# Order of the first loads and splits, and five products less in the routing, in a decoder layer on one core

## The chip, the core and the metric

The kernel runs on one core of a Trainium2 chip. A core has five engines that run side by side and wait for each other by semaphores: TensorE (PE; PEld is its load of weights), VectorE (DVE), ScalarE (ACT), GpSimd (POOL) and SyncE (SP), which here only issues transfers. Sixteen DMA engines move the data. The metric is the device time of one execution in microseconds, the median of several.

## What is computed

One decoder layer on 256 tokens of width 2048 in float32: attention with two groups of heads, then a mixture of 16 experts of which each token uses two. Cut to what matters here:

```python
h = rmsnorm(x, attn_norm_g)                 # 256 x 2048
proj = h @ w_in                             # 2048 x 6152
# fox heads: softmax attention with a forget gate; moba heads: with a relative bias
fo = rmsnorm(fox_attention(...), fox_out_norm_g)
mo = rmsnorm(moba_attention(...), moba_out_norm_g)
x = x + concat(fo, mo) @ w_out              # 2048 x 2048
t = rmsnorm(x, ffn_norm_g)
group = argmax(t @ w_group_router + b)      # 1 of 4 groups
e_logits = (t @ w_expert_router + b)[group] # then 2 of its 4 experts
top_p, top_i = top_k(softmax(e_logits), 2)
hid = silu(t @ w_gate[e]) * (t @ w_up[e])   # all 16 experts: 2048 x 512 each
y = (hid * combine) @ w_down[e]             # 512 x 2048 each
out = rmsnorm(x + y, final_norm_g)
```

## The kernel before

**Weights in two parts.** A float32 product is made of three faster ones: each operand is split into a high part, rounded to the fast type, and a low part, what is left. ScalarE writes the high part (`high`, `high_block`, `high_hT`; an activation that copies, for the tokens with the norm's factor of each feature as its scale) and VectorE the low part (`low`, `low_block`, `low_hT`). TensorE then adds high x high, low x high and high x low into one bank.

**The input projection.** The weights come through a ring of six slots of 1 MB, each split in two halves, for which there are four split buffers. TensorE works through the slots in order. The first slot is loaded in four blocks of 512 columns (`ring[:, 0, ...]`, line 441, on SyncE's queue), so that work can begin before all of it is there. The tokens come transposed in parts (`xT`), the first part of two rows of 128 features by ScalarE's own queue (line 586), the table of factors (`small[:, 0:GAIN_COLS]`, 24 KB) on the same queue behind it (line 587). Three warm-up products on zeros run on TensorE before any data is there (line 1406).

**Order at the start.** The order is written out by hand. On ScalarE: wait for the factors, then tokens 0, block 0, tokens 1, block 1, block 2, block 3, tokens 2 and 3, and then halves. VectorE has the same order for the low parts. TensorE's `first_slot` takes block n with tokens n mod 2, and waits for the high parts of both, then for the low part of the tokens, then for the low part of the block.

**The middle.** Each of four groups of heads goes through twelve slots; attention for one group runs in the shadow of the next one's projection. Then sixteen slots of the output projection follow (`OUT_ORDER`). The last one, `last_slot`, is mixed with the transposes of the new activations (`new_xT`) and the router's products (`route`, `route_last`).

**The routing.** After the router's last four products (`route_last(1)`, 20 columns each) TensorE raises `routed_pe`. VectorE then ranks the logits, makes a mask of experts for each token, and raises `small_dve` to 7; TensorE forms the tokens' positions from the mask with products of 16 to 32 columns; VectorE makes the pick matrices from them; TensorE gathers the tokens of the first two experts (`first_gather`, line 1694), and the first expert product starts (line 1742). In between TensorE runs products by the identity whose result nobody reads, `keep_busy(n)` with n columns: one of 256 ahead of `route_last(1)`, three of 512 behind it, one of 64 behind the counts. A float32 product of this kind shows as two records.

**The expert weights.** SyncE issues them 1 MB at a time in the order of use, into 18 slots of a ring that also takes over space from the attention, and four places used once. The first are let go slot by slot as the output projection ends: `sp.wait_ge(halves_used, N_HALVES)` stands ahead of four of them, which `last_slot` releases. One more waits for `routed_pe`. All behind it wait for `moe_used`, which TensorE raises with the last product on a slot. The experts go in eight pairs; each pair has 24 loads.

Of the kernel before, what the change touches and what calls it, by code (L numbers as in the profile page):

```python
# [86 lines left out]
GAIN_COLS, LASTING, FIRST_COLS = COLS["gT"].stop, COLS["relT"].start, COLS["onehot"].stop  # L87
# [53 lines left out]
def layer(nc, x_in, xT_in, small_in, w_in, w_out, w_gate, w_up, w_down, g_final, out):  # L141
    ctx = ExitStack()
    with ctx:
        def sem(name):
            return ctx.enter_context(nc.semaphore(name))
# [3 lines left out]
        start, attention = ExitStack(), ExitStack()  # L149

        def sb(name, shape, dt=F32, until=ctx):
            return until.enter_context(nc.sbuf_tensor(name, shape, dt))
# [65 lines left out]
        small = sb("small", [P, C_N], F32, until_experts)  # L218
# [11 lines left out]
        def of(name, rows_=P):  # L230
            return small[0:rows_, COLS[name]]

        ident, tri, ones, strict = of("ident"), of("tri"), of("ones"), of("strict")
# [34 lines left out]
        bank = [ctx.enter_context(nc.psum_tensor(f"bank{i}", [P, 512], F32)) for i in range(8)]  # L268
# [3 lines left out]
        gains_loaded = sem("gains_loaded")  # L272
# [291 lines left out]
        def _(act):  # L564
# [9 lines left out]
            def high(h, n):  # L574
# [8 lines left out]
                    act.wait_ge(halves_used, done - SPLITS + 1)  # L583
                nc.scalar.activation(w_hi[:, n % SPLITS, :], ring[:, at, cols], ACT.Copy).then_inc(halves_hi, 1)  # L584

            act.dma_start(xT[:, 0:XT_PARTS[0][1], :], xT_in[:, 0:XT_PARTS[0][1], :]).then_inc(xT_in_s[0], 16)
            act.dma_start(small[:, 0:GAIN_COLS], small_in[:, 0:GAIN_COLS]).then_inc(gains_loaded, 16)
            act.wait_ge(lf_zero, 1)
            nc.scalar.activation(sd[:, :], lf[:, 0, FOX:FOX + 2], ACT.Copy)
            def high_block(n):  # L590

                act.wait_ge((*first_block_in, slot_in[0])[n], 16)
                half, cols = n // 2, slice(n % 2 * 512, (n % 2 + 1) * 512)
                nc.scalar.activation(w_hi[:, half, cols], ring[:, 0, n * 512:(n + 1) * 512], ACT.Copy).then_inc(blocks_hi, 1)

            act.wait_ge(gains_loaded, 16)
            def high_hT(k):
                for c, (k0, _) in enumerate(XT_PARTS):
                    if k == k0:
                        act.wait_ge(xT_in_s[c], 16)  # L600
                nc.scalar.activation(hT_hi[:, k, :], xT[:, k, :], ACT.Copy,
                                     scale=gT[:, k:k + 1]).then_inc(hT_hi_ready, 1)

            for k in range(2):
                high_hT(k)
                high_block(k)
            for n in range(2, 4):
                high_block(n)
            for k in range(2, 4):
                high_hT(k)  # L610
# [261 lines left out]
        def _(dve):  # L872
# [40 lines left out]
            def low_block(n):  # L913

                dve.wait_ge(blocks_hi, n + 1)
                half, cols = n // 2, slice(n % 2 * 512, (n % 2 + 1) * 512)
                nc.vector.tensor_tensor(w_lo[:, half, cols], ring[:, 0, n * 512:(n + 1) * 512],
                                        w_hi[:, half, cols].bitcast(F32),
                                        ALU.subtract).then_inc((blocks_split, halves_split)[n % 2], 1)

            def low_hT(k):
                dve.wait_ge(hT_hi_ready, k + 1)
                nc.vector.scalar_tensor_tensor(out=hT_lo[:, k, :], in0=xT[:, k, :], scalar=gT[:, k:k + 1],
                                               in1=hT_hi[:, k, :].bitcast(F32), op0=ALU.mult,
                                               op1=ALU.subtract).then_inc(hT_ready, 1)

            for k in range(2):
                low_hT(k)
                low_block(k)
            for n in range(2, 4):  # L930
                low_block(n)
            for k in range(2, 4):
                low_hT(k)
# [429 lines left out]
        def _(pe):  # L1363
# [41 lines left out]
            for _ in range(WARM_UPS):  # L1405
                nc.tensor.matmul(bank[6][:, :], sqs[:, 0, 0:P], sqs[:, :, :].rearrange("p o t -> p (o t)"), start=True,
                                 stop=True)
# [105 lines left out]
            for s in range(SLOTS_QKV):  # L1513
                period(0, s, False)
                if s == 3:
                    pe.wait_ge(first_loaded, 16)
                    nc.tensor.matmul(bank[7][0:HEADS, 0:384], of("relT", BUCKETS + 1), of("onehot", BUCKETS + 1),
                                     start=True, stop=True).then_inc(small_pe, 1)
# [9 lines left out]
                if s == 8:  # L1528
# [8 lines left out]
                                     stop=True).then_inc(small_pe, 1)  # L1537
# [14 lines left out]
            def new_xT(cb, halves=range(HALF)):  # L1552
                for half in halves:

                    if cb == 3:
                        pe.wait_ge(last_x_begun, half + 1)
                    else:
                        pe.wait_ge(x_added, 2 * cb + 2)
                    for k in range(4 * cb, 4 * cb + 4):
                        if k == 14:  # L1560
                            pe.wait_ge(x_added, 7 + half)
                        at = k % 2 * T + half * P
                        to = LAST_XT_BANK[half] if cb == 3 else XT_BANK[cb]
                        last = nc.tensor.transpose(bank[to + k % 4 // 2][:, at:at + P],
                                                   x_rows(half, k), ident)
                        if k % 2 and (half or cb == 3):
                            last.then_inc(xt_full, 1)
# [4 lines left out]
                pe.wait_ge(wsmall_ready, 2)  # L1572
                return narrow_product(bank[4], newT, wr, NG + NE, range(4 * cb, 4 * cb + 4), 0, KD - 5)

            def keep_busy(n):

                nc.tensor.matmul(bank[4][:, 0:n], ident, small[:, 0:n], start=True, stop=True)

            def last_slot(dst):

                first = 2 * (SLOTS_OUT - 1)
                for half in range(HALF):
                    for part in range(2):
                        pe.wait_ge(halves_split, 2 * SLOTS_QKV * HEAD_GROUPS + first + part + 1)
                        for kk in range(2):
                            k = KD - 4 + 2 * part + kk
                            last = split_product(bank[dst + half][:, :], (oT_hi, oT_lo), (w_hi, w_lo), k,
                                                 slice(half * P, (half + 1) * P),
                                                 lambda w, kk=kk, part=part: w[:, (first + part) % SPLITS,
                                                                               kk * 512:(kk + 1) * 512],  # L1590
                                                 False, k == KD - 1)
                        if half == 1 and part == 0:
                            pe.wait_ge(parts_moved, 1)
                            add_quarters(bank[5], router_parts, NG + NE, stop=False)
                            new_xT(3, (0,))
                    if half == 0:
                        last.then_inc(last_half_full, 1)
                        route(2).then_inc(parts_ready, 1)
                last.then_inc(halves_used, 2)
# [46 lines left out]

            route_last(0)
            new_xT(3, (1,))
            keep_busy(256)
            route_last(1).then_inc(routed_pe, 1)  # L1650
            for _ in range(3):
                keep_busy(512)

            pe.wait_ge(small_dve, 7)
            masks = mask[:, :, :].rearrange("p h e -> p (h e)")
# [5 lines left out]
            for half in range(HALF):  # L1661
                last = nc.tensor.matmul(bank[2][:, 0:NE], ones, mask[:, half, :], start=half == 0, stop=half == 1)
            last.then_inc(routed_pe, 1)
            keep_busy(64)


            def scatter(dst, half, cb, u=1):
# [175 lines left out]
```

## Time and profile before

| | us |
|---|---|
| median of 3 runs | 866.75 |
| lowest, highest | 866.47, 868.29 |
| the profiled execution | 866.65 |
| its span, first to last instruction | 864.8 |
| busy in it: TensorE | 843.9 (98%) |
| VectorE | 359.3 (42%) |
| ScalarE | 280.4 (32%) |
| GpSimd | 42.6 (5%) |
| bytes moved | 281.45 MB, mean 325 GB/s |

The profile is of one execution, and the durations below are from it. Busy says nothing of an engine's pace, and what one engine's idle time costs is to be read from who waits for it. `PEclk` is the clock that TensorE was granted, as a share of 2.4 GHz.

### The profile page before, as it was taken

What the parts mean: (1) busy time and instruction counts of PE and PEld (TensorE: products, weight loads), DVE (VectorE), ACT (ScalarE), POOL (GpSimd) and SP (SyncE); (2) the same over time, 40 slices, a digit from 0 to 9 for tenths busy, and PEclk for the clock granted to TensorE, in tenths of its full rate; (3) what the DMA queues carried; (4) which work ended last, traced back from release to release, by engine and by line L of the source; (5) the groups of instructions that cost most, each with busy time, mean ns of one, the idle gap of its engine ahead of it and who ended that gap; (6) DMA issues with size and microseconds to landing.
All of it is one profiled execution on the core that took longest, in us unless ns stands there. A gap on an engine that the chain in (4) does not pass through costs nothing.

```text
span 864.8 us, 10860 instructions
## 1 busy us (share of the span) xinstructions
PE 843.9 (98%) x4156; PEld 526.6 (61%) x4156; DVE 359.3 (42%) x613; ACT 280.4 (32%) x425; POOL 42.6 (5%) x47
## 2 busy tenths in 40 slices
PE   9999999999999999999999999999999999999894
PEld 6788888888888888887443444444444444444332
DVE  6455764556566467655221230412304113041135
ACT  6564554564454455443014110111101111011014
POOL 0102030012002001000000000000000000000002
PEclk9999999999999999999999999999999999999997
DMA  9995656457445677957999999999999999999994
GB/s 334 387 335 200 195 172 219 162 177 236 152 147 193 194 280 266 336 189 283 413 421 421 423 421 420 421 422 420 421 421 421 422 421 420 422 421 421 421 419 153
DMA packets 66651, 281.45 MB, mean 325 GB/s; under 512 B 4880, under 2 KB 4912, under 8 KB 42160
## 3 DMA queue, kind: packets, MB, share of 16 engines
q1 hardware_dynamic: 65104, 276.33, 82.0%
q0 software_dynamic: 1216, 4.24, 1.5%
q8 instruction: 30, 0.49, 0.2%
q10 hardware_dynamic: 288, 0.29, 0.1%
q14 instruction: 13, 0.11, 0.0%
HBM read 278.70 MB, written 2.14 MB: 325 GB/s over the span
## 4 chain that ended last, share of the span: by engine, by line
PE 87%; DMA 10%; DVE 1%; ACT 1%; issue 1%; DVEq 0%; ACTq 0%; SPq 0%
PE bank L1742 21%; PE bank L1371 13%; PE bank L1373 13%; PE bank L1372 13%; PE bank L1792 11%; PE bank L1709 6%; DMA early_b<-in_w_down 3%; DMA late_slot<-in_w_down 3%; DMA ring<-in_w_gate 3%; PE bank L1670 1%; PE bank L1422 1%; PE bank L1671 1%; PE bank L1454 1%; PE bank L1431 1%; PE bank L1509 1%
## 5 line engine op out<-in xcount | busy, mean ns | idle before, releaser
L909 DVE TENSOR_TENSOR w_lo<-ring,w_hi 128x1024 fp32r<-128x1024 f32 x126 | 161.7, 1287 | 112.4 <-ACT w_hi L584 111.7
L584 ACT ACTIVATE w_hi<-ring 128x1024 fp32r<-128x1024 f32 x126 | 131.9, 1058 | 111.5 <-PE bank L1373 101.0
L1371 PE MATMUL bank<-w_hi,hT_hi 128*128 128x512 f32 x368 | 146.0, 397 | 0.0
L1373 PE MATMUL bank<-w_hi,hT_lo 128*128 128x512 f32 x368 | 143.5, 390 | 0.0
L1372 PE MATMUL bank<-w_lo,hT_hi 128*128 128x512 f32 x368 | 143.3, 389 | 0.0
L1742 PE MATMUL bank<-ring,xeT 128*64 128x512 f32 x352 | 99.9, 596 | 0.7 <-DMA ring<-in_w_gate 0.7
L1250 DVE TENSOR_TENSOR xeT<-bank,small 128x512 f32<-128x512 f32 x31 | 21.5, 692 | 173.4 <-PE bank L1709 173.4
L755 ACT ACT_TABLE_LOAD x8 | 10.3, 1283 | 215.7 <-PE bank L1742 215.7
L1373 PEld LDWEIGHTS bank<-w_hi,hT_lo 128*128 128x128 f32 x368 | 69.1, 188 | 14.8
L1371 PEld LDWEIGHTS bank<-w_hi,hT_hi 128*128 128x128 f32 x368 | 69.1, 188 | 14.1 <-issue 0.4
L1372 PEld LDWEIGHTS bank<-w_lo,hT_hi 128*128 128x128 f32 x368 | 69.2, 188 | 13.7
L1742 PE MATMUL bank<-extra,xeT 128*64 128x512 f32 x232 | 75.2, 596 | 1.4 <-DMA extra<-in_w_gate 1.4
L1742 PE MATMUL bank<-early_a,xeT 128*64 128x512 f32 x232 | 74.9, 596 | 0.0
L1709 PEld LDWEIGHTS bank<-picks,x 128*128 128x128 f32 x496 | 57.2, 192 | 20.3 <-issue 20.3
L1709 PE MATMUL bank<-picks,x 128*128 128x128 f32 x496 | 62.0, 280 | 0.0
L1304 DVE TENSOR_TENSOR y_lo<-bank,y_hi 128x512 fp32r<-128x512 f32 x32 | 22.1, 692 | 91.2 <-ACT y_hi L766 91.1
L1742 PEld LDWEIGHTS bank<-ring,xeT 128*64 128x64 f32 x352 | 30.4, 137 | 46.6 <-issue 45.6
L766 ACT ACTIVATE y_hi<-bank 128x512 fp32r<-128x512 f32 x32 | 19.1, 598 | 102.4 <-PE bank L1792 102.4
L1371 PE MATMUL bank<-w_hi,oT_hi 128*128 128x512 f32 x128 | 51.2, 400 | 0.3 <-DVE x L1067 0.3
L1742 PE MATMUL bank<-early_b,xeT 128*64 128x512 f32 x112 | 50.3, 595 | 0.9 <-DMA ring<-in_w_gate 0.9
L1373 PE MATMUL bank<-w_hi,oT_lo 128*128 128x512 f32 x128 | 50.0, 390 | 0.0
L1372 PE MATMUL bank<-w_lo,oT_hi 128*128 128x512 f32 x128 | 49.9, 389 | 0.0
(225 smaller groups left out, 1019.4 us busy)
## 6 DMA issues: line engine op xcount, KB each, us to landing
ring<-in_w_in SPq DMA_DIRECT2D x40, 1024.0 KB, 5.1
ring<-in_w_up SPq DMA_DIRECT2D x22, 1024.0 KB, 19.2
ring<-in_w_gate SPq DMA_DIRECT2D x22, 1024.0 KB, 19.0
ring<-in_w_out SPq DMA_DIRECT2D x16, 1024.0 KB, 5.1
early_a<-in_w_gate SPq DMA_DIRECT2D x16, 1024.0 KB, 17.2
ring<-in_w_down SPq DMA_DIRECT2D x16, 1024.0 KB, 22.1
extra<-in_w_gate SPq DMA_DIRECT2D x15, 1024.0 KB, 21.3
early_a<-in_w_down SPq DMA_DIRECT2D x15, 1024.0 KB, 23.5
```

The source lines that it names most:

```text
L584: nc.scalar.activation(w_hi[:, n % SPLITS, :], ring[:, at, cols], ACT.Copy).then_inc(halves_hi, 1)
L755: nc.scalar.activation(sg[:, :], bank[0][:, :], ACT.Silu).then_inc(gate_read, 1)
L766: nc.scalar.activation(y_hi[:, cb * 512:(cb + 1) * 512], bank[2 + cb][:, :], ACT.Copy).then_inc(y_moved_act, 1)
L909: ins = nc.vector.tensor_tensor(w_lo[:, n % SPLITS, :], ring[:, at, cols], w_hi[:, n % SPLITS, :].bitcast(F32), ALU.subtract)
L1250: nc.vector.tensor_tensor(xeT[:, 4 * c:4 * c + 4, :], bank[GATHER_BANKS[c]][:, :].rearrange("p (k s) -> p k s", k=4), gT[:, 2 * KD + 4 * c ...
L1304: nc.vector.tensor_tensor(y_lo[:, cols], bank[2 + cb][:, :], y_hi[:, cols].bitcast(F32), ALU.subtract).then_inc(y_moved_dve, 1)
L1371: nc.tensor.matmul(dst, hi, rhs_of(rhs[0]), start=first, stop=False)
L1372: nc.tensor.matmul(dst, hi, rhs_of(rhs[1]), start=False, stop=False)
L1373: return nc.tensor.matmul(dst, lo, rhs_of(rhs[0]), start=False, stop=last)
L1709: last = nc.tensor.matmul(bank[GATHER_BANKS[c]][:, k * P:(k + 1) * P], x_rows(half, kd), pickD[:, half, :], start=(half == 0), stop=(half ...
L1742: last = nc.tensor.matmul(bank[m][e * CAP:(e + 1) * CAP, :], xeT[:, kd, e * CAP:(e + 1) * CAP], s[e][:, k * 512:(k + 1) * 512], start=(kd ...
L1792: last = nc.tensor.matmul(bank[2 + cb][e * CAP:(e + 1) * CAP, :], hidT[:, k, e * CAP:(e + 1) * CAP], s[e][:, cb * 512:(cb + 1) * 512], sta ...
```

## The change

ScalarE issues the factors ahead of the first tokens. It splits block 0 before it waits for the factors, then tokens 0 and 1, then blocks 1 to 3. VectorE has the same new order. The five `keep_busy` products are gone; the warm-up products stay.

```diff
+            act.dma_start(small[:, 0:GAIN_COLS], small_in[:, 0:GAIN_COLS]).then_inc(gains_loaded, 16)
             act.dma_start(xT[:, 0:XT_PARTS[0][1], :], xT_in[:, 0:XT_PARTS[0][1], :]).then_inc(xT_in_s[0], 16)
-            act.dma_start(small[:, 0:GAIN_COLS], small_in[:, 0:GAIN_COLS]).then_inc(gains_loaded, 16)
...
-            act.wait_ge(gains_loaded, 16)
             def high_hT(k):
...
+            high_block(0)
+            act.wait_ge(gains_loaded, 16)
             for k in range(2):
                 high_hT(k)
-                high_block(k)
-            for n in range(2, 4):
+            for n in range(1, 4):
                 high_block(n)
...
+            low_block(0)
             for k in range(2):
                 low_hT(k)
-                low_block(k)
-            for n in range(2, 4):
+            for n in range(1, 4):
                 low_block(n)
...
-            def keep_busy(n):
-
-                nc.tensor.matmul(bank[4][:, 0:n], ident, small[:, 0:n], start=True, stop=True)
-
...
             route_last(0)
             new_xT(3, (1,))
-            keep_busy(256)
             route_last(1).then_inc(routed_pe, 1)
-            for _ in range(3):
-                keep_busy(512)
 
             pe.wait_ge(small_dve, 7)
...
             last.then_inc(routed_pe, 1)
-            keep_busy(64)
```

## Rows read from the trace of the kernel before

**Rows 1.** The page's chain that ended last, shares of the span by line.

```profile
PE bank L1742 21%; PE bank L1371 13%; PE bank L1373 13%; PE bank L1372 13%; PE bank L1792 11%; PE bank L1709 6%; DMA early_b<-in_w_down 3%; DMA late_slot<-in_w_down 3%; DMA ring<-in_w_gate 3%; PE bank L1670 1%; PE bank L1422 1%; PE bank L1671 1%; PE bank L1454 1%; PE bank L1431 1%; PE bank L1509 1%
```

**Rows 2.** Windows: from:to, length, busy us (x instructions) per engine, clock, DMA share, GB/s.

```profile
7.00:320.00 313.00, 313.00 (x1489) 259.78 (x1490) 185.10 (x269) 168.19 (x253) 33.77 (x32) 1.00 0.66 223
...
402.00:403.00 1.00, 1.00 (x9) 0.85 (x8) 1.00 (x2) 0.25 (x1) 0.00 (x0) 1.00 0.00 0
...
415.00:419.00 4.00, 4.00 (x28) 2.45 (x29) 0.69 (x1) 0.00 (x0) 0.00 (x0) 1.00 0.96 350
...
550.00:650.00 100.00, 100.00 (x517) 44.54 (x518) 24.33 (x47) 10.69 (x16) 0.00 (x0) 1.00 1.01 421
```

**Rows 3.** Timeline of SyncE's queue, 400 to 430: start, us, engine, line, what.

```profile
401.98 0.33 SPq L477 DMA_DIRECT2D first_gate<-in_w_gate  x1
...
414.91 0.33 SPq L477 DMA_DIRECT2D first_gate<-in_w_down  x1
```

**Rows 4.** Timeline of the first 8.5 us.

```profile
0.75 1.82 SPq L441 DMA_DIRECT2D ring<-in_w_in  x4
...
1.02 0.40 ACTq L586 DMA_DIRECT2D xT<-in_xT  x1
...
1.41 4.73 PE L1406 MATMUL bank<-sqs 128*128 128x512 f32 x6 [1.41 <-POOL sqs L818]
...
1.45 0.45 ACTq L587 DMA_DIRECT2D small<-in_small  x1
...
5.68 0.51 ACT L601 ACTIVATE hT_hi<-xT,small 128x256 fp32r<-128x256 f32 x1 [2.26 <-DMA small<-in_small]
...
6.10 0.61 ACT L594 ACTIVATE w_hi<-ring 128x512 fp32r<-128x512 f32 x1
...
6.85 0.70 PE L1489 MATMUL bank<-w_hi,hT_hi 128*128 128x512 f32 x2 [0.71 <-ACT w_hi L594]
```

**Rows 5.** DMA issues at the start: count, KB each, us from issue to landing.

```profile
ring<-in_w_in SPq DMA_DIRECT2D x1, 256.0 KB, 3.5
...
xT<-in_xT ACTq DMA_DIRECT2D x1, 256.0 KB, 3.8
...
small<-in_small ACTq DMA_DIRECT2D x1, 24.0 KB, 4.2
```

**Rows 6.** Timeline, VectorE at 15 us and TensorE at 17.8.

```profile
15.01 1.23 DVE L909 TENSOR_TENSOR w_lo<-ring,w_hi 128x1024 fp32r<-128x1024 f32 x1 [0.63 <-ACT w_hi L584]
...
17.84 0.39 PE L1371 MATMUL bank<-w_hi,hT_hi 128*128 128x512 f32 x1
```

**Rows 7.** Timeline of the routing; last row is of the chain of waits.

```profile
404.33 1.04 PE L1642 MATMUL bank<-small,heads_rows 128*128 128x20 f32 x8 [0.24 <-DVE heads_rows L1107]
...
405.21 2.82 PE L1577 MATMUL bank<-small 128*128 128x512 f32 x6
...
407.27 0.19 DVE L1194 TENSOR_TENSOR mask<-rt 128x32 f32<-128x32 f32 x1
...
407.87 0.30 PE L1657 MATMUL bank<-mask,small 128*128 128x32 f32 x2
...
408.68 0.41 PE L1577 MATMUL bank<-small 128*128 128x64 f32 x2
...
409.25 2.05 PE L1694 MATMUL bank<-picks,x 128*128 128x128 f32 x16
...
411.30 3.58 PE bank L1742 x16
```

**Rows 8.** TensorE's last product, and a window after it.

```profile
852.48 0.39 PE L1671 MATMUL bank<-y_lo,pickT_odd 128*128 128x512 f32 x1
...
855.00:856.00 1.00, 0.00 (x0) 0.00 (x0) 0.77 (x5) 1.00 (x3) 0.90 (x1) 0.58 0.06 16
```

**Rows 9.** Products of two lines: x count, duration ns min/median/max, first to last start.

```profile
L1406 PE MATMUL bank<-sqs x6: 593/1057/1219, 1.4 to 5.5; 128*128 128x512 f32 x6
...
L1577 PE MATMUL bank<-small x6: 592/593/676, 405.2 to 407.4; 128*128 128x512 f32 x6
```


## The prediction

> **What bounds the kernel now.** I read the page's chain of waits first, then the table by windows, and only then the engine rows of the two places that the diff touches. TensorE is named in most of the chain, but near its end the chain runs through three weight loads of 3% of the span each, 26 to 28 us [rows 1]. The windows say why: from 550 to 650 us the DMA engines are busy all the time at 421 GB/s, and no faster stretch is seen anywhere [rows 2]. So there are two halves. From 7 to 320 us TensorE has no idle time at all, the DMA only 66% of its time [rows 2]: that half ends sooner by what its first product starts sooner. The second half is a stream of expert weights that ends when its bytes are through. The stream begins at 401.98, when the projection's last products have released slots (the DMA stands at 0 GB/s in 402 to 403); one more load is let go by the routing in between, and the next one at 414.91 by the first expert product [rows 2, 3]. That last one comes a little late: from 415 to 419 the rate is 350 GB/s where 421 is the level, (421 - 350) / 421 x 4 = 0.67 us of transfer lost [rows 2]. Whatever moves the issue at 414.91 against the one at 401.98 therefore moves the end: later at full price, earlier up to those 0.67 us.
>
> **Part one, the start.** ScalarE issues the tokens at 1.02 and the factors at 1.45; they land 3.8 and 4.2 us later, at 4.82 and 5.65 [rows 4, 5]. The first activation waits for the later one and starts at 5.68; the split of weight block 0 is behind it and ends at 6.71; the first product starts at 6.85, which is 0.14 after its last operand [rows 4]. Block 0, the first of the four loads issued from 0.75 on, had landed long before, at 0.75 + 3.5 = 4.25 [rows 4, 5]. After the change ScalarE splits block 0 first, 4.27 to 4.88 (0.61 us), under cover of the wait for tokens and factors. The activation of tokens 0 starts when both have landed. Early end: the tokens, issued second at 1.45, still need 3.8 us, 5.25. Late end: the same two loads with the same bytes are through when they are now, 5.65. From there 0.51 us of activation and 0.14 to the product give 5.90 or 6.30. But TensorE is in its warm-up products until 1.41 + 4.73 = 6.14 [rows 4], so the early end is cut to about 6.15. The gain is 0.55 to 0.70 us; I take 0.6, since the late end is the present landing of the pair and needs no luck. Outside of both ends: the tokens could be as late as 1.45 + 4.2 plus what the factors take ahead of them; if the 0.85 us between the two landings were all added again, the gain is 0 or slightly negative (-0.2).
> The Trainium skill ("DMA: Bandwidth & Descriptors", section "Queues, rings and completion order") says that on each DMA engine the descriptors of one queue are consumed in the order of the ring. By that the small packets of the factors stand ahead of the tokens, and the tokens land no sooner than about 5.65: the sum would be by the late end, 0.55 us instead of 0.6. That the two landings above come in the order of issue agrees with it.
>
> Does the 0.6 us stay? After its first start TensorE takes some 1.4 us on each of the four blocks, ScalarE needs 0.61 for one and 0.5 for a row of tokens: it stays ahead, and blocks 1 to 3 keep their order. VectorE has the low part of block 0 done before the first activation is. A later wait for a transfer that the shift could run into is the third slot, whose low part VectorE ends at 15.01 + 1.23 = 16.24 while its first product starts at 17.84 [rows 6]: 1.6 us of cover against a shift of 0.6. TensorE idles nowhere in 7 to 320 [rows 2], so no wait for a transfer is there to swallow it, and I carry the whole 0.6 to the issue at 401.98. The other queues are not moved past anything: SP's list is the same, GpSimd waits for the factors and then for a table that lands far later.
>
> **Part two, the routing.** Five products go. The 256-column one lies in TensorE's wait for a copy, which lasts until 404.33: nothing. The three of 512 columns run from 405.21 to 408.03 beside VectorE's ranking chain. VectorE has the mask at 407.27 + 0.19 = 407.46, and the product that reads it starts at 407.87, behind the fillers [rows 7]. Without them it starts at some 407.55, 0.1 us after its operand as elsewhere: 0.32 us gained, all of it on the path (counts, positions, picks, gather, first expert product). The bounds are 0 (the load of weights takes up the difference) and 0.4. The 64-column one is over at 409.09 and the gather starts at 409.25 on the picks: nothing. So 0.3 us in the issue at 414.91, inside the 0.67 us that the stream can win there.
>
> **What the fillers cover.** They also keep TensorE at work. The granted clock is 1.00 everywhere from 7 us to the end of the experts [rows 2], 2.4 GHz. It is at its lower level, 1.2 GHz, twice. At the end the last product is over at 852.48 + 0.39 = 852.87; the mean of 855 to 856 is 0.58, that is, 0.16 us at 1.00 and the rest at 0.50, so the clock fell at 855.16, 2.3 us after [rows 8]. At the start I go by durations, which tell the level where a record of the clock may be missing: six records of the warm-up of 512 columns take 4.73 us, 0.79 each, while six of the same form take 2.82, 0.47 each, at 405 [rows 4, 7]; the longest of the first is 1219 ns and the shortest, the last one, 593, which is the duration of the second kind [rows 9]. So work at the lower level lasted from 1.41 to about 5.3, 3.9 us, before the clock rose.
> Without fillers TensorE ends the router's products at 405.37, and then has nothing until 407.55, eight products of 16 or 32 columns, and nothing again until the gather at about 408.93 [rows 7]. That is 3.6 us with hardly a column in it, where the end of the kernel fell after 2.3, and before it lie only 20-column products and transposes since 401.95. I take it that the clock falls. As late as at the end it falls at 407.7; 3.9 us at the lower level reach to 411.6; needed work lies in them from 408.93, 2.7 us at half the pace, so 1.35 us are lost in gather and first products, and some 0.15 on the small ones before. I take 1.5. Both ends: the fall comes late or the return early, 0.7; the climb begins only with the gather, and all 3.9 us lie on needed work, 1.95. With the clock held the price is 0.
> The Trainium skill ("TensorE: Matmul & The Clock Gate", section "Part 1: The HAM clock gate (the "warmup" mystery)") has the throttled clock as the default state that activity releases and idleness brings back, and its section "Part 4: PE-mode transpose" says that transposes do not count as busy in the same way. By that rule the stretch without fillers is emptier still than TensorE's rows look, and the sum is the one with the fall; with a clock that held it would be 1.5 us lower. The drop at the end of the kernel agrees with the first; no row here shows the second.
>
> **The sum.** Start -0.6; mask product -0.3; lower clock +1.5: the issue at 401.98 comes 0.6 earlier, the issue at 414.91 later than now by 1.5 - 0.3 - 0.6 = 0.6, and as the stream is already dry there, the end moves by +0.6. After that point there are three loads at once and each pair frees slots faster than the 24 MB are read, so nothing more is added. The profiled execution took 866.65 us (its span 864.8 and 1.85 around it), the median is 866.75: forecast 866.75 + 0.6 = 867.3 (rounded down with the start's early end).
>
> **Rivals.**
> 1. The clock holds. For it: 3.3 us of 20-column products and transposes, 401.9 to 405.2, did not bring it down before, although a filler of 256 columns is in them. Against it: the fall 2.3 us after the last product at the end. Then only the two gains are left: -0.6 - 0.3 = -0.9, 865.8.
> 2. The other side: the clock falls and is slow to return, because the gather's 128-column products and their gaps do not bring it back. It is decided at one place, the first expert product. If gather (2.05 us) and product (3.58 us) both run wholly at half the pace [rows 7], the issue at 414.91 is 5.6 us late, less 0.9: +4.7, 871.4. It counts as slower from a lower-clock price of 2.6 us on, that is, if the lower level covers 5.3 us of needed work. For it: the gather is the work that has to bring the clock back, and products of that size are not seen at the lower level anywhere. Against it: the start needed only 3.9 us.
> 3. The start gives nothing: the tokens, now second in the queue and behind small packets, land at 5.65 + 0.85. Then -0.3 + 1.5 = +1.2, 868.0. For it: the factors, 24 KB, landed 0.85 us after 256 KB of tokens, so they are not cheap. Against it: their issue is 0.43 earlier and the sum of bytes the same.
> 4. More gain than the sum has. The start is capped at 0.7 by the warm-up and the stream at 0.67; only an effect that no row names could make it 1.8.
>
> **How the numbers follow.** The forecast 0.50; rival 1, 0.27; rival 2, 0.12; rival 3, 0.07; rival 4, 0.04. About 0.2% (1.7 us) is what a measurement of this kernel tells from no change. The forecast's own range is 866.4 to 867.9 (lower-clock price 0.7 to 1.95, start 0.55 to 0.7, rounded outward). The range for 8 in 10 takes in rival 1 down to 865.3 and the lower part of rival 2: 865.3 to 869.2. Faster by over 0.2% is rival 4 and strays around rival 1: 0.07. Slower is rival 2 above its point, and the upper strays of 3: 0.16. The rest, 0.77, is no change.
>
> **What would show it.** Start: first product at 6.15 to 6.3 and split of block 0 before 5; if it is later than 6.6, the tokens' landing was mis-sized. Carry: the issue that stands at 401.98 comes at 401.3 to 401.5. Mask product: starts 0.1 us after VectorE's mask. Clock: a window of the stretch between the router's products and the first expert product with a granted clock of 0.50, and gather products farther apart than 0.13 us; if it reads 1.00 all through, the third step is wrong and the time is 865.8. Stream: the GB/s just after the first expert product's issue fall below 350, and stand at 421 after; if the end does not move with that issue, my reading of the second half is wrong.

## The result, and the profile after

The change made the kernel slower by 0.26%: median 869.31 us (869.03 to 870.05, 8 runs) against 866.74 (866.47 to 868.29, 8 runs), ratio 1.0026 with a 95% interval of 1.0017 to 1.0036. That is +2.6 us where +0.6 was forecast, and 0.1 above the top of the range. Executions in the same, fast state are compared throughout, and one of the kernel before that took 3076 us is left out. The profiled execution took 869.04 us, its span 867.2, which is 2.4 more than the 864.8 of before; all differences in this section are between these two executions. The ratios here and below are taken over all executions with their interval, and need not equal the quotient of the two medians.

The start, in the timeline of the changed kernel (start, us, engine, line, what; in brackets idle time and what ended it), to be laid beside [rows 4]:

```profile
1.04 0.43 ACTq L586 DMA_DIRECT2D small<-in_small  x1
...
1.41 5.49 PE L1406 MATMUL bank<-sqs 128*128 128x512 f32 x6 [1.41 <-POOL sqs L818]
1.51 0.45 ACTq L587 DMA_DIRECT2D xT<-in_xT  x1
...
3.65 0.63 ACT L594 ACTIVATE w_hi<-ring 128x512 fp32r<-128x512 f32 x1 [0.17 <-DMA ring<-in_w_in]
...
6.64 0.91 ACT L600 ACTIVATE hT_hi<-xT,small 128x256 fp32r<-128x256 f32 x2 [2.36 <-DMA xT<-in_xT]
...
7.20 0.86 PE L1489 MATMUL bank<-w_hi,hT_hi 128*128 128x512 f32 x2 [0.31 <-ACT hT_hi L600]
```

And the landings, by DMA issues of the same stretch (KB each, us from issue to landing), beside [rows 5]:

```profile
xT<-in_xT ACTq DMA_DIRECT2D x1, 256.0 KB, 5.0
...
small<-in_small ACTq DMA_DIRECT2D x1, 24.0 KB, 2.8
```

Block 0 is split at 3.65 as meant. But the tokens, issued 0.49 later than before, took 5.0 us in place of 3.8 and landed at 6.51. ScalarE then stood idle for 2.36 us on them, and the first product came at 7.20, 0.35 later than the 6.85 of before, not 0.6 earlier. A further 0.17 is lost within the first block: the first product on block 1 starts at 8.82 against 8.31.

The routing in the changed kernel's timeline, beside [rows 7]:

```profile
404.84 1.04 PE L1638 MATMUL bank<-small,heads_rows 128*128 128x20 f32 x8 [0.68 <-DVE heads_rows L1107]
...
407.78 0.19 DVE L1194 TENSOR_TENSOR mask<-rt 128x32 f32<-128x32 f32 x1
...
408.03 0.63 PE L1650 MATMUL bank<-mask,small 128*128 128x32 f32 x2 [2.15 <-DVE mask L1194]
...
409.92 3.78 PE L1686 MATMUL bank<-picks,x 128*128 128x128 f32 x16
```

TensorE now waits for the mask (idle from 405.88 to 408.03) and begins 0.06 after it ends, against 0.41 before: 0.35 gained. Then the gather takes 3.78 us in place of 2.05. The windows of the changed kernel say why (from:to, length, busy us and instructions of TensorE, its weight loads, VectorE, ScalarE, GpSimd, then clock, DMA share, GB/s):

```profile
404.00:406.00 2.00, 1.20 (x10) 0.97 (x8) 1.54 (x9) 1.34 (x4) 0.00 (x0) 1.00 0.83 328
406.00:408.00 2.00, 0.00 (x0) 0.00 (x0) 1.79 (x12) 0.45 (x1) 0.00 (x0) 0.71 0.94 385
408.00:413.00 5.00, 4.97 (x22) 4.86 (x23) 1.88 (x8) 1.52 (x2) 0.00 (x0) 0.50 1.00 406
413.00:414.00 1.00, 1.00 (x6) 0.61 (x6) 0.26 (x1) 0.00 (x0) 0.00 (x0) 0.66 1.03 434
414.00:415.00 1.00, 1.00 (x8) 0.30 (x6) 0.87 (x6) 0.00 (x0) 0.00 (x0) 1.00 1.00 418
...
417.00:418.00 1.00, 1.00 (x9) 0.78 (x8) 0.06 (x1) 0.00 (x0) 0.00 (x0) 1.00 0.14 57
418.00:419.00 1.00, 1.00 (x11) 1.00 (x10) 0.00 (x0) 0.00 (x0) 0.00 (x0) 1.00 1.08 164
```

A mean of 0.71 over 406 to 408 is 0.84 us at 1.00 and the rest at 0.50: the granted clock fell from 2.4 to 1.2 GHz at 406.84, 0.96 us after the last router product. By 0.66 in the window of 413 it rose at 413.68. From 417 to 418 the DMA engines have run dry (57 GB/s, busy share 0.14); from 418 on they are busy again, at first with 164 GB/s, on the loads that SyncE issues from 417.32 on. SyncE's queue of the changed kernel, beside [rows 3]:

```profile
402.50 0.33 SPq L477 DMA_DIRECT2D first_gate<-in_w_gate  x1
...
417.32 0.33 SPq L477 DMA_DIRECT2D first_gate<-in_w_down  x1
```

So the whole difference of 2.4 us is there at 417 us: the first issue is 0.52 later (the start, of which more below), and from the one to the other it is 14.82 us where it was 12.93, +1.89 (the routing). The second part falls into 0.35 gained at the mask, +0.51 from the mask product to the gather (1.89 against 1.38), and +1.74 from the gather to the second issue (7.40 against 5.66 from [rows 3] and [rows 7]). The first expert product divides these 1.74. Before:

```profile
411.23 0.64 PE L1742 MATMUL bank<-first_gate,xeT 128*64 128x512 f32 x1
```

After:

```profile
413.63 0.66 PE L1734 MATMUL bank<-first_gate,xeT 128*64 128x512 f32 x1
```

From the gather's start to it are 3.71 in place of 1.98; from it to the second issue 3.69 in place of 3.68. All of the 1.74 is in the gather; the first expert product starts as the clock comes back. The lower clock thus costs 2.25 us.

The fall is not one of the profiled execution alone. The mean granted clock over a whole execution is 0.989 to 0.991 in all eight executions of the changed kernel, and 0.993 to 0.996 in all 94 executions of the kernel before that were taken beside the experiments.

### The profile page after: what moved, and what is told of

The parts are those of the page before. It is cut to its first block, busy times and chain, and to the rows that moved or that the text cites. A ratio compares the mean times of both kernels' runs of the same rounds, so it can differ in the third digit from the quotient of the medians.

```text
span 867.2 us, 10840 instructions
## 1 busy us (share of the span) xinstructions
PE 844.6 (97%) x4146; PEld 528.0 (61%) x4146; DVE 359.6 (41%) x613; ACT 280.3 (32%) x425; POOL 42.7 (5%) x47
## 4 chain that ended last, share of the span: by engine, by line
PE 89%; DMA 7%; DVE 2%; issue 1%; ACT 1%; DVEq 0%; ACTq 0%
PE bank L1734 23%; PE bank L1371 13%; PE bank L1373 13%; PE bank L1372 13%; PE bank L1784 12%; PE bank L1701 6%; DMA early_b<-in_w_down 3%; DMA ring<-in_w_gate 3%; PE bank L1662 1%; PE bank L1663 1%; PE bank L1422 1%; PE bank L1454 1%; PE bank L1431 1%; PE bank L1509 1%; DMA xT<-in_xT 1%
```

## The experiments

Two issues of SyncE are the gauge of every run: that of `first_gate` with `in_w_gate` (401.98 before, below "first issue") and that with `in_w_down` (414.91, "second issue"). Each kernel is the kernel before with the edit shown; medians stand beside those of the kernel before, taken on the same chip.

**Five products out, start as before.**

```diff
-            keep_busy(256)
...
-            for _ in range(3):
-                keep_busy(512)
...
-            keep_busy(64)
```

> The kernel before with the five products that nobody reads taken out; the start as before. Theory: the two parts of the change add up, and the fillers' part is worth +1.9 us (mask product 0.35 sooner, lower clock 2.25 dearer), the start's +0.5. Then 868.6 here, the issue by SyncE that stood at 401.98 stays within 0.1 of it, the one at 414.91 comes at 416.8, the clock reads 0.50 somewhere in 406 to 414. Rival, the whole +2.4 us are the clock's and the start costs nothing: 869.1. Rival, the clock falls only together with the later start: 866.4.

Median 868.54 against 866.64; ratio 1.0021 (1.0008 to 1.0033). First issue 402.10, second 416.81: 14.71 between them, +1.78. The clock is 0.50 up to 413, by the window of this kernel:

```profile
408.00:413.00 5.00, 5.00 (x24) 4.89 (x23) 1.60 (x6) 1.46 (x2) 0.00 (x0) 0.50 1.01 419
```

The mean clock is 0.989 to 0.992 in all seven executions, so the fall is in each of them. By the medians (+1.9 of +2.6) the products are about three quarters of the loss.

**The new start alone,** with all five products kept (the start of the change's diff).

> The change's start (factors issued first, block 0 split first) with all fillers kept. Theory: tokens land at about 6.5 instead of 4.8, the first product starts at about 7.2, SyncE's issue at 402.5 instead of 401.98, clock 1.00 to the end of the experts, and the time is 867.2 (+0.5). Rival, the start costs nothing at the end: 866.7.

Median 867.38; ratio 1.0004 (0.9995 to 1.0013). The interval takes in no change; it leaves out the forecast gain of 0.6 us, a ratio of 0.9993. In the trace the tokens took 4.8 us, the first product came at 6.99 and the first issue at 402.24; from there to the second it was 12.91, as before. Against the one trace of the kernel before this start is at +0.26, and at +0.52 in the changed kernel. But the old start varies by as much: see the table "The start in all traces" below. So a loss at the start is not shown, only that the gain did not come. Of the 0.26 between the two traces of the new start 0.21 is there at the first product, as the tokens landed that much earlier here. The warm-up products vary too: 4.28 us here, 4.73 before, and 5.49 in the changed kernel and also in the run ahead of this one, whose start is that of before.

**Tokens first, block 0 split first:** the queue's order stays as before, only the splits move.

```diff
             act.dma_start(xT[:, 0:XT_PARTS[0][1], :], ...)
             act.dma_start(small[:, 0:GAIN_COLS], ...)
...
-            act.wait_ge(gains_loaded, 16)
...
+            high_block(0)
+            act.wait_ge(gains_loaded, 16)
             for k in range(2):
                 high_hT(k)
-                high_block(k)
-            for n in range(2, 4):
+            for n in range(1, 4):
                 high_block(n)
```

VectorE has the same order.

> Tokens issued first as before, block 0 split ahead of the wait for the factors; all fillers kept. If the loss at the start came from the order of the two loads, tokens land at 4.8 and factors at 5.65 as before, the first product starts at 6.2 to 6.35, and the time is 866.2 (-0.5). If it came from the new order of the splits, the first product is at 6.9 or later and the time 867.2.

Median 866.41; ratio 0.9997 (0.9988 to 1.0006). The timeline of this kernel's start and of TensorE around 28 us:

```profile
1.06 0.43 ACTq L586 DMA_DIRECT2D xT<-in_xT  x1
...
5.73 0.91 ACT L600 ACTIVATE hT_hi<-xT,small 128x256 fp32r<-128x256 f32 x2 [1.07 <-DMA small<-in_small]
...
6.29 0.73 PE L1489 MATMUL bank<-w_hi,hT_hi 128*128 128x512 f32 x2 [0.57 <-ACT hT_hi L600]
...
28.34 0.81 PE L1517 MATMUL bank<-small 33*16 33x384 f32 x2
29.28 1.29 PE L1392 MATMUL bank<-xT,small 128*32 128x256 f32 x20
```

The same two lines at 28 us in the kernel before:

```profile
28.81 0.81 PE L1517 MATMUL bank<-small 33*16 33x384 f32 x2
29.55 0.85 PE L1392 MATMUL bank<-xT,small 128*32 128x256 f32 x12
```

The first product is 0.56 us earlier than in the trace of before, about the gain that I had forecast for the change. But the first issue is only 0.24 earlier, at 401.74. At line 1517 the lead is still 0.47; at line 1392, the narrow products of the forget gates, it is 0.27. They read the last part of the tokens, issued at 16.18 and landed 12.8 us later, at 29.0. The lead of the start reaches the second half only where the tokens' last load allows it. The end did not show it: the interval takes in no change.

**Tokens alone on ScalarE's queue, but later:** at 1.38, the factors behind the blocks on SyncE's; block 0 split first, all five products kept.

```diff
-            act.dma_start(xT[:, 0:XT_PARTS[0][1], :], ...)
-            act.dma_start(small[:, 0:GAIN_COLS], ...)
+            act.wait_ge(sq_added, 1)
+            act.dma_start(xT[:, 0:XT_PARTS[0][1], :], ...)
...
+            sp.dma_start(small[:, 0:GAIN_COLS], ...)
             xT_load(1)
```

> ScalarE issues the first tokens at about 1.5 us, the moment at which the changed kernel does, but with no factors ahead of them on its queue: they go on SyncE's queue behind the four blocks. Block 0 is split first, fillers kept. What is read is the landing of the first tokens. If the small packets ahead of them on the same queue delayed them (3.8 us became 5.0), they land here within 3.8 us, before 5.4. If the later issue did, in competition with SyncE's loads, they land 4.8 to 5.1 us after it, at 6.3 or later. The factors land late and the time is 867 to 868.

Landings in this kernel:

```profile
xT<-in_xT ACTq DMA_DIRECT2D x1, 256.0 KB, 4.6
...
small<-in_small SPq DMA_DIRECT2D x1, 24.0 KB, 4.9
```

Tokens issued at 1.02 land at 4.82 (before), at 1.38 with nothing ahead of them at 5.98, at 1.51 behind the factors at 6.51 (6.32 in the run with the start alone). The first step is 0.36 later in and 1.16 later out with no factors in the way, and the 4.6 us lie above the 3.4 to 4.0 of all traces with tokens issued at 1.02 to 1.06. The second step, 0.13 in and 0.53 out (0.34 in the other trace), has a slope in the same region. So most of the delay is there without the factors ahead, and no share of their packets can be told apart from it. SyncE issues four blocks in the same two microseconds; that these are what a later issue runs into is argued, not shown, and the later issue has one trace. The late factors cost this kernel its own start: first product 8.14, the second issue at 416.31, the profiled execution 868.02. Its median is 869.53, ratio 1.0032 (1.0021 to 1.0043); why the other executions are later than the profiled one is open.

**Shorter fillers:** is it the width or the presence that holds the clock?

```diff
-            keep_busy(256)
...
-            for _ in range(3):
-                keep_busy(512)
+            for n_cols in (432, 432, 432):
+                keep_busy(n_cols)
...
-            keep_busy(64)
```

> The start as before; of the fillers only the three behind the router's products stay, at 432 columns instead of 512, so that they end before VectorE has the mask. Theory: the clock stays at 1.00 and the mask's product starts 0.35 us sooner, the issue at 414.91 comes 0.3 sooner, and the stream gives that on: 866.4 (-0.3). Rival, the 256- or 64-column filler is needed for the clock: a reading of 0.50 in 406 to 414 and 868 to 868.6.

Median 866.84; ratio 0.9997 (0.9988 to 1.0006). Two of the eleven executions stand at 868.3 and 868.5, and the profiled one is the first of them. Windows of that execution:

```profile
404.00:405.00 1.00, 0.33 (x4) 0.36 (x4) 0.70 (x4) 0.34 (x2) 0.00 (x0) 1.00 0.74 303
405.00:406.00 1.00, 1.00 (x8) 1.00 (x8) 0.81 (x5) 1.00 (x1) 0.00 (x0) 0.64 1.00 426
406.00:408.00 2.00, 2.00 (x3) 0.96 (x4) 1.78 (x12) 0.29 (x1) 0.00 (x0) 0.50 0.98 414
408.00:409.00 1.00, 1.00 (x3) 0.53 (x2) 0.16 (x1) 0.78 (x2) 0.00 (x0) 0.65 1.07 442
```

The clock fell at 405.28, in the router's own products, before any of the three fillers had begun; the fillers then ran at half the pace (3.85 us for the three) and held up the mask product until 409.50. The clock was back at 408.7, so from here the rest ran at 1.00, and the time between the issues was 14.19. Without any filler the fall is there in every execution of two kernels; with these three it is shown for this one. How many of the others had it is open, as the time alone does not tell: of the 94 executions of the kernel before, with all its fillers, 12 stand at 868.3 or more.

**The 256-column filler kept, three of 432, none of 64.**

> The start as before. The filler of 256 columns ahead of the router's last products stays, the three of 512 are cut to 432, the one of 64 goes. Theory: it is the 256-column one that kept the clock from falling in some executions of the kernel with three short fillers only; so every execution here holds 2.4 GHz, the mask's product starts 0.35 us sooner, 866.4, and no execution is above 867.5 by more than the kernel before has. Rival, the 64-column one was it, or the shorter fillers are: some executions at 868 and over.

Median 866.62 against 866.72; ratio 0.9998 (0.9989 to 1.0007), with three of eleven executions at 867.6 to 867.8. In the profiled one the clock is 1.00 throughout and the issues are 12.66 apart, 0.27 less than before: the fillers over the mask were longer than needed, and that much of the mask product's 0.35 can be had with the clock held. The end did not show it. The expectation that no execution would stand high was missed, and the profiled one, 867.57, is one of the three: an execution can be late with the clock at 1.00, and that the 256-column filler is what prevents the fall is not shown.

**2 us of fillers in the path of the routing:** `keep_busy(512)` three times in place of `keep_busy(64)`.

> The kernel before with three 512-column fillers in place of the 64-column one: 2.0 us more of TensorE ahead of the gather, at full clock. Theory, the stream of expert weights runs dry there and every delay of the first expert product's end moves the end: +2.0 us, 868.7, SyncE's issue at 416.9, the clock 1.00. Rival, the changed kernel lost its time in some other way than by this delay: less than +0.5 here.

Median 868.66; ratio 1.0022 (1.0012 to 1.0033). The issues are 14.90 apart, +1.97, at a clock of 1.00. Window of this kernel:

```profile
415.00:419.00 4.00, 4.00 (x28) 2.33 (x24) 1.70 (x10) 0.00 (x0) 0.00 (x0) 1.00 0.57 186
```

By the medians the end moved by 1.9 us, and in the trace it is 2.1 later with the second issue 2.3 later, after a stretch in which the DMA engines run dry as in the changed kernel. So a delay of the second issue costs about as much with the clock held as with the clock low.

**2 us of fillers in the first expert pair,** behind the second issue.

```diff
                     product(0, j)
+                    if at_once and j == 1:
+                        for _ in range(5):
+                            nc.tensor.matmul(bank[4][:, 0:240], ident, small[:, 0:240], start=True, stop=True)
```

> The kernel before with five more products of 240 columns, 2.0 us, ten us later: in the first pair, ahead of its third gather. Theory: there the stream is some ten loads ahead, and the same delay costs nothing at the end: 866.7, within 0.3. Rival, TensorE's time is worth the same everywhere: +2.0, 868.7.

Median 868.13; ratio 1.0015 (1.0006 to 1.0024). My expectation was missed. A window of this kernel:

```profile
470.00:480.00 10.00, 10.00 (x59) 4.95 (x59) 0.76 (x2) 4.14 (x5) 0.00 (x0) 1.00 0.95 356
```

The same window of the kernel before:

```profile
470.00:480.00 10.00, 10.00 (x56) 4.50 (x54) 0.69 (x1) 1.56 (x2) 0.00 (x0) 1.00 1.01 416
```

The delay, 2.3 us from 424.38 on, does not hurt where it stands but some 45 us later, where SyncE's issues come 2.6 us later (459.01 for one that came at 456.42) and the stream runs short: 60 GB/s less for 10 us are 1.4 us of transfer at 421. With the windows on both sides (406 against 423 ahead of it, 414 against 424 behind it) it is 2.1 us; the end stands 1.4 further behind the second issue.

**The same delay in the fifth pair.**

> The same five products of 240 columns, 2.0 us, as in the delay of the first pair, but in the fifth pair. In the first pair they cost 1.4 us, and the stream fell to 356 GB/s from 470 to 480. Theory: only the first pair has no spare loads under way; by the fifth, TensorE (54.4 us a pair) has run some 20 us ahead of the stream (59.8 us a pair), so 0 at the end, 866.7, within 0.3. Rival, TensorE's time counts in every pair: +1.4 to +2.0.

Median 867.13 against 866.8; ratio 1.0001 (0.9992 to 1.001). There, 2.3 us of added products (638.81 on) cost nothing that can be measured. The fifth pair has the spare that the first has not.

**Factors on SyncE's queue behind block 0, tokens first on ScalarE's,** block 0 split first.

```diff
-            act.dma_start(small[:, 0:GAIN_COLS], ...)
...
+                if n == 1:
+                    sp.dma_start(small[:, 0:GAIN_COLS], ...)
```

> Tokens first and alone on ScalarE's queue; the factors on SyncE's queue behind block 0, issued at about 1.2; block 0 split first; fillers kept. If what counts for a load at the start is how early it is issued, the factors land before 5.2 and the tokens at 4.7 to 5.0, and the first product starts when the warm-up ends, 5.7 to 6.2: 866.0 to 866.3. If SyncE's queue is the slower place, the factors land at 6 and nothing is gained: 866.7 or more, since blocks 1 to 3 are 0.45 later too.

Median 866.82; ratio 1.0001 (0.9992 to 1.001), so the expected 866.0 to 866.3 was missed. The profiled execution (877.22) ran at a clock of 0.95 all along, so I take only landings and waits from it. Tokens landed after 3.4 us, factors after 3.4, and the first activation could start at 4.62, a microsecond before that of the kernel before. The list of TensorE's waits of this kernel, 5 to 60 us (us in total, times, longest):

```profile
PE bank L1393 <- DMA xT<-in_xT: 1.2, 1, 1.2
```

The lead met the tokens' last load, as in the run with tokens first, where it was smaller.

**Tokens first, and their last load ahead of slot 5's.**

```diff
             shared_load(4)
+            xT_load(4)
             shared_load(5)
-            xT_load(4)
```

> Tokens first, block 0 split first, fillers kept, and on SyncE's queue the last part of the tokens ahead of the load of slot 5. In the run with tokens first the first product was 0.56 us sooner, but the issue at the projection's end only 0.24: the narrow products of the forget gate waited for the last tokens' landing at 29.1. Theory: with that load earlier the wait is gone and the whole 0.5 arrives, SyncE's issue at 401.4 to 401.5, 866.1. Rival, slot 5 lands later and TensorE waits there instead: no better than 866.4.

Median 867.2 against 866.8; ratio 1.0 (0.9991 to 1.0009). Line 1392 now follows line 1517 after 0.74, as before the change, and starts at 29.10; the first issue comes at 401.63, 0.35 earlier than before where 0.5 was expected. So the wait was the tokens' load. But in the profiled execution (867.69) the clock fell although all five fillers are in place:

```profile
404.00:406.00 2.00, 2.00 (x10) 1.48 (x11) 1.54 (x10) 1.56 (x2) 0.00 (x0) 0.68 1.00 422
406.00:408.00 2.00, 2.00 (x4) 0.97 (x3) 1.30 (x8) 0.51 (x2) 0.00 (x0) 0.50 1.02 426
408.00:410.00 2.00, 2.00 (x11) 1.22 (x11) 0.21 (x2) 1.01 (x1) 0.00 (x0) 0.97 0.99 406
```

Five of its eleven executions stand at 867.4 to 868.3 and six at 866.0 to 867.2. That the upper ones are those with a fallen clock is shown for the profiled one only; the mean clock does not separate them (0.994 in the four slowest, and also in one at 866.03).

**Both together:** this start, the 256-column filler and three of 432.

> Tokens first, block 0 split first, last tokens earlier, the 256-column filler kept, the three of 512 cut to 432, the one of 64 gone. Each gain is separate by the theory: start -0.5, mask product -0.3; the clock 1.00 in most executions: 865.8 to 866.0. Rival, the stream's limit behind 415 takes the mask product's gain: 866.1.

Median 866.69 against 866.8; ratio 0.9997 (0.9988 to 1.0006). The profiled execution (867.77, the slowest of the eleven) has the issues at 401.73 and 414.38, the second 0.53 earlier than before, and still ends 1.2 later.

**What the end does with the issue.** From the second issue to the end of the span, by the profiled executions:

| kernel | second issue | span | difference |
|---|---|---|---|
| before | 414.91 | 864.8 | 449.9 |
| after | 417.32 | 867.2 | 449.9 |
| five products out | 416.81 | 866.5 | 449.7 |
| start alone | 415.15 | 864.9 | 449.8 |
| tokens first | 414.65 | 864.5 | 449.9 |
| tokens alone, later | 416.31 | 866.2 | 449.9 |
| three of 432 | 416.52 | 866.5 | 450.0 |
| last tokens earlier | 416.23 | 865.9 | 449.7 |
| delay in the routing | 417.23 | 866.9 | 449.7 |
| delay in the fifth pair | 415.15 | 865.3 | 450.2 |
| 256 and three of 432 | 415.22 | 865.8 | 450.6 |
| delay in the first pair | 415.47 | 866.8 | 451.3 |
| both together | 414.38 | 866.0 | 451.6 |

Nine of thirteen agree within 0.3 us, over a spread of 2.7 us in the issue. Tokens first is among them: its second issue and its end are both 0.3 earlier, which its median does not tell from no change. The delay in the first pair is explained by its windows; that in the fifth pair is 0.3 off. The two kernels with the fillers of 256 and three of 432 are 0.7 and 1.7 off, and no window shows a lower rate in them. The traces narrow it down. The last load of weights in the chain of waits (issued, us to landing), before:

```profile
813.55 28.08 DMA early_b<-in_w_down
```

In the kernel with both together:

```profile
814.11 28.72 DMA early_b<-in_w_down
```

By 835.00 this kernel has moved 274.87 MB and the kernel before 274.77: its stream as a whole is 0.2 us ahead. Yet this load lands at 842.83 against 841.63, the 1.2 us that its end is later. So here the loss is not in the rate of the stream but in when single loads of it are complete; why that is stays open, and with it whether an earlier second issue can be turned into time.

**The start in all traces.** First activation on the tokens, first product, first issue; the kernel on a low clock is left out.

| kernel | activation | product | issue |
|---|---|---|---|
| old start: before | 5.68 | 6.85 | 401.98 |
| five products out | 5.60 | 6.78 | 402.10 |
| three of 432 | 6.04 | 7.21 | 402.33 |
| 256 and three of 432 | 6.27 | 7.44 | 402.56 |
| delay in the routing | 6.03 | 7.20 | 402.33 |
| delay in the first pair | 6.24 | 7.41 | 402.56 |
| delay in the fifth pair | 5.88 | 7.05 | 402.24 |
| new start: after | 6.64 | 7.20 | 402.50 |
| start alone | 6.43 | 6.99 | 402.24 |
| tokens first | 5.73 | 6.29 | 401.74 |
| last tokens earlier | 5.75 | 6.31 | 401.63 |
| both together | 5.89 | 6.46 | 401.73 |
| tokens alone, later | 7.58 | 8.14 | 403.39 |

The old start has means of 5.96, 7.13 and 402.30, the new one of 6.54, 7.10 and 402.37. So the pair of loads is through 0.6 us later in the new start, and that takes all that the early split of block 0 gives. The trace of the kernel before has the earliest first issue of its seven. With the tokens first and block 0 split first, all three traces are ahead of all seven.

## Why the prediction was right or wrong

**What bounds the kernel: right.** The end moved by 2.4 with the second issue, the ends of seven further kernels stand as far behind theirs, and a delay made at a clock of 1.00 cost about the same. The rate just after it fell below 350 GB/s as named (57 and 164 in the windows from 417 to 419).

**The start, −0.6: the gain did not come.** The step that failed is the landing of the tokens. I gave them 5.25 (the old duration moved) to 5.65 (the pair is through when it is now). They landed at 6.51, and at 6.32 with the start alone. Both ends rest on durations of one trace with the tokens issued at 1.02, and a later issue stretches them: 0.36 us later in is 1.16 later out, even with no factors ahead of them. That one trace was also an early one: the first activation stands at 5.68 in it and at 5.60 to 6.27 in the seven traces of the old start, a spread as wide as the gain. The words "if the 0.85 us between the two landings were all added again" named the place (6.50) but gave it a chance of 0.07, and by the run with the tokens alone the reason given, the small packets, is not what most of the delay comes from. The rule of the Trainium skill ("DMA: Bandwidth & Descriptors", "Queues, rings and completion order") that one queue's descriptors are consumed in order agrees with the trace, factors 3.84 and tokens 6.51; the estimate of 5.65 that I had hung on it missed by 0.9, as most of the delay is there with nothing ahead of the tokens in their queue.

**The whole 0.6 carried to the first issue: wrong too, though the change did not get to test it.** I argued that TensorE idles nowhere in 7 to 320, so no wait for a transfer is there to swallow a gain, and named the third slot as the tightest later wait. An engine without idle time shows only that its operands came in time, not by how much. The tokens' last load landed at 29.0 and its reader started at 29.28, 0.3 behind it; against the 29.55 of before that leaves 0.27 of the lead, and the other 0.2 of 0.47 was lost.

**The mask product, −0.3: right,** 0.35, and it starts 0.06 after its operand.

**The lower clock: right as a mechanism, mis-sized as a term.** This is the other term that failed. Taken 1.5 with an upper bound of 1.95, measured 2.25. Two sizes in it were off in one direction. I let the clock fall 2.3 us after the last product, as at the kernel's end [rows 8]; it fell after 0.96, behind 20-column products and transposes rather than behind wide products. And I took its return after 3.9 us of work, from the start; here it stayed low for 6.8 us, 5.65 of them from the mask product on. The bound of 1.95 let only 3.9 us of needed work be slow, which was itself the measured value of one other place and no bound. Rival 2, a slow return, lies on this side, but the place that was to decide it, the first expert product, ran at full pace (3.69 against 3.68), and its price of 5.6 did not come.

**"After that point nothing more is added": not so in general.** The delay in the first pair shows that it has no spare. For this change it made no difference, since its whole delay lies ahead of the second issue.

Between the two profiled executions the misses add up: the start +0.5 instead of −0.6 is 1.1, the clock 0.75; against the forecast of +0.6 that gives +2.4, the span's difference. Of the 1.1 only the missing gain of 0.6 is shown; the other 0.5 stands against one early trace of the old start, and the ratio of the start alone, 1.0004, is not clear of 1. The direction named, a little slower, was in part luck: it came from a sum in which a loss was sized too small and a gain was no gain. A slowdown of over 0.2%, which is what came, had a chance of 0.16.

## What to carry to other kernels

Before swapping two small loads at the head of a kernel, read how the duration from issue to landing changes with the moment of issue, and how far it spreads over several traces. A gain of 0.6 us cannot be read off one trace where the old start alone spreads by 0.6. Move the compute order first (tokens first, block split first) and leave the urgent load at the head of its queue. Products whose result nobody reads may be what holds the clock for the products behind them: price them by the low clock over all needed work until it is seen to return, not by their own place. A gain at the head has to be followed past each later load that it now meets, and full occupation of an engine says nothing about the spare of its loads: that is read as landing against the start of the reader.

## What the hardware showed that I had not expected

- The landing of the same 256 KB at the head of the kernel: 3.4 to 4.0 us when issued at 1.02 to 1.06 (eleven traces), 4.6 at 1.38 (one), 4.8 and 5.0 at 1.51 and 1.52, beside SyncE's loads.
- The granted clock fell while TensorE still ran 20-column products (at 405.28 with three fillers to come), and in one execution with all five fillers in place (at 404.7, by the 0.68 of 404 to 406). With fillers back to back it was back after 3.4 us (405.28 to 408.7, and 404.7 to 408.1); in the two kernels without fillers, with the idle time, the small products and then the gather, it took 6.8.
- The same six warm-up products took 4.28 to 5.49 us from one execution to the next, a difference between their slow and fast pace: the moment at which the clock rises at the start is not fixed.
